# Moving the loads behind the top-k choice to GpSimd's queue, the gates' load to an earlier place, and writing GpSimd's long operations in parts

## The diff under test

The store of the group 1 choice moves from SP (behind value tile 10) to GpSimd, behind difference 11. The loads of `ki`, the store of the group 0 choice and the query loads into `qi` move from SP (value tiles 12 and 13) to GpSimd, behind difference 12, in a new function. The softmax part's gates are loaded before `nslope`, `sink` and everything after head 4, and not after the first band loads. Four kinds of GpSimd operation are written as 2 or 4 instructions over slices.

```diff
--- before.py
+++ after.py
@@ -1099,7 +1099,9 @@
         wait_row_stored(pool, k)
         v = value_place(plain, w_raw, k)
         previous = previous_place(k)[0:key_tile(k)[1]].rearrange("p (k n) -> p k n", k=4)
-        nc.gpsimd.tensor_tensor(v, previous, v, ALU.subtract).then_inc(v_done, 1)
+        for m in range(0, 4, 2):
+            ins = nc.gpsimd.tensor_tensor(v[:, m:m + 2], previous[:, m:m + 2], v[:, m:m + 2], ALU.subtract)
+        ins.then_inc(v_done, 1)
 
     def store_choice(sp, g):
         sp.wait_ge(sel_ready, CHOICE_ORDER.index(g) + 1)
@@ -1121,24 +1123,26 @@
             wait_keys_stored(sp)
             sp.wait_ge(row_read, 1)
             load_stick_keys(sp, scr, 0, first_keys, early_in["kc_in"][0])
-        elif k == 10:
-            store_choice(sp, 1)
         elif k == 12:
-            sp.wait_ge(sel_st, 16)
-            store_choice(sp, 0)
-            load_stick_keys(sp, scr, 1, ki, early_in["kc_in"][1])
             for part in range(2):
                 sp.dma_start(early_in["tail"][DH * part:DH * part + DH, :].bitcast(F32),
                              scr["k_c"][part, TAIL_HEAD, :, TAIL_FROM:]).then_inc(early_in["kc_in"][TAIL_HEAD], 16)
-        elif k == 13:
-            sp.wait_ge(sel_st, 16 * GROUPS)
-            for m in range(1, HEADS // 2):
-                load_query_pair(sp, scr["q_c"][1], early_in["queries"][1][m], m, early_in["q_in"][1][m])
         elif k == 14:
             for h in SPLIT_HEADS:
                 load_stick_keys(sp, scr, h, h_hi[:, h, :], early_in["kc_in"][h], FIRST_PIECE, TAIL_FROM)
             for m in (1, 2):
                 load_query_pair(sp, scr["q_c"][0], early_in["queries"][0][m], m, early_in["q_in"][0][m])
+
+    def load_behind_choice(pool):
+
+        pool.wait_ge(sel_st, 16)
+        pool.wait_ge(sel_ready, GROUPS)
+        wait_keys_stored(pool)
+        load_stick_keys(pool, scr, 1, ki, early_in["kc_in"][1])
+        store_choice(pool, 0)
+        pool.wait_ge(sel_st, 16 * GROUPS)
+        for m in range(1, HEADS // 2):
+            load_query_pair(pool, scr["q_c"][1], early_in["queries"][1][m], m, early_in["q_in"][1][m])
 
     def store(sp, u):
         kind, m, c = prods[u]
@@ -1226,8 +1230,11 @@
 
         for n in range(1, len(tiles) - 1):
             pool.wait_ge(w_hi_done, n)
-            nc.gpsimd.tensor_tensor(key_weights[:, n % 4, 1], w_raw[:], key_weights[:, n % 4, 0].bitcast(F32),
-                                    ALU.subtract).then_inc(w_lo_done, 1)
+            for k in range(0, KT, 2):
+                ks = slice(k, k + 2)
+                ins = nc.gpsimd.tensor_tensor(key_weights[:, n % 4, 1, ks], w_raw[:, ks], key_weights[:, n % 4, 0, ks].bitcast(F32),
+                                              ALU.subtract)
+            ins.then_inc(w_lo_done, 1)
 
 
         n = len(tiles) - 1
@@ -1252,6 +1259,10 @@
         nc.gpsimd.memset(previous_place(0)[0:1], 0.0).then_inc(v_zero, 1)
         for k in range(TILES - LATE - 1):
             difference(pool, k)
+            if k == 11:
+                store_choice(pool, 1)
+            elif k == 12:
+                load_behind_choice(pool)
 
     @block.tensor
     def _(pe):
@@ -1661,7 +1672,10 @@
 
         def multiply_gates(i):
             pool.wait_ge(share_done, i + 1)
-            nc.gpsimd.tensor_tensor(gates[i], gates[i], gate_share[:], ALU.mult).then_inc(gate_done, 1)
+            for c in range(4):
+                at = slice(2 * P * c, 2 * P * c + 2 * P)
+                ins = nc.gpsimd.tensor_tensor(gates[i][:, at], gates[i][:, at], gate_share[:, at], ALU.mult)
+            ins.then_inc(gate_done, 1)
 
 
         multiply_gates(0)
@@ -1896,6 +1910,7 @@
     loads += [(WUK_AFTER, "queries", at["q_raw"], scr["q_a"].rearrange("m p q -> p m q")), (None, None, None, None)]
     loads += [(None, "queries", at["wuk"][DH * side:DH * side + DH, side::2, :], t["w_uk"][side::2].rearrange("h d r -> d h r"))
               for side in range(2)]
+    loads.append((5, "gate", at["gate"], scr["gate"][:, :, 0:8, :].rearrange("g p c q -> p g c q")))
     loads += [(None, "band", at["nslope"], t["neg_slope"]), (None, "band", at["sink"], t["sinks"].partition_broadcast(P))]
     after = 4
     loads.append((after, "queries", at["wuv"], t["w_uv"]))
@@ -1906,8 +1921,7 @@
             loads += [(after, "band", at["kb"][DH * part:DH * part + DH, g, :, a:a + n].bitcast(F32),
                        scr["k_b"][part, :, :, c:c + n].rearrange("k d n -> d k n")) for a, c, n in pieces]
         if g == 1:
-            loads += [(after, "band", at["band"][1], t["band_distance"][1]),
-                      (5, "gate", at["gate"], scr["gate"][:, :, 0:8, :].rearrange("g p c q -> p g c q"))]
+            loads.append((after, "band", at["band"][1], t["band_distance"][1]))
     own, near = (scr["v_b"][a:a + n].rearrange("(g p) d -> p g d", g=GROUPS) for a, n in ((N_META, MINE), (N_META + NEAR_AT, P)))
     loads += [(after, "band", at["vb"][:, :, 1, :], own), (after, "band", at["vb"][N_META:NEAR, :, 0, :], near)]
     loads += [(after, "band", at["vb"][0:N_META, g, 0, :], scr["v_b"][0:N_META, :]) for g in range(GROUPS)]
@@ -2127,7 +2141,10 @@
             pool.wait_ge(w_in[i], 16)
             nc.gpsimd.tensor_copy(hi, raw).then_inc(w_hi_done, 1)
             pool.wait_ge(w_hi_done, i + 1)
-            nc.gpsimd.tensor_tensor(lo, raw, hi.bitcast(F32), ALU.subtract).then_inc(w_lo_done, 1)
+            for c in range(4):
+                at = slice(2 * P * c, 2 * P * c + 2 * P)
+                ins = nc.gpsimd.tensor_tensor(lo[:, at], raw[:, at], hi[:, at].bitcast(F32), ALU.subtract)
+            ins.then_inc(w_lo_done, 1)
 
     def wait_slot(engine, u):
```

## The computation

```python
h = rmsnorm(x, g_norm)
proj = jnp.einsum('btd,de->bte', h, w_in)      # 1024 -> 5064 columns, split among the mixers
# A: indexer scores, top 256 keys chosen for each query, softmax over the chosen latents
score = jnp.einsum('bqh,bqhs->bqs', wi * H_IDX ** -0.5, jax.nn.relu(jnp.einsum('bqhd,bsd->bqhs', qi, k_idx) * D_IDX ** -0.5))
_, idx = lax.top_k(jnp.where(admissible, score, -jnp.inf), k_sel)
# B: sliding window of two 64-frame chunks, with sinks
# C: stick-breaking attention, 8 heads
z = jnp.einsum('bqhd,bshd->bhqs', qb, k) * D_HEAD ** -0.5
sp = jnp.where(causal, jax.nn.softplus(z), 0.0)
a = jnp.exp(jnp.where(causal, z - lax.cumsum(sp, axis=3, reverse=True), -jnp.inf))
y_c = jnp.einsum('bhqs,bshd->bqhd', a, v)
y = jnp.concatenate([y_a * jax.nn.silu(g_a), y_b * jax.nn.silu(g_b), y_c * jax.nn.silu(g_c)], axis=-1)
out = rmsnorm(x + jnp.einsum('bte,ed->btd', y, w_out), final_norm_g)
```

## The kernel as it stood

| | |
|---|---|
| measured times | 636.97, 657.3, 658.15 us (median 657.3) |
| profiled execution | 639.53 us, span of its slowest core 637.7 us |
| PE busy in the span | 614.9 us (96%) |
| DVE, ACT, POOL busy | 422.4 (66%), 342.6 (54%), 107.9 us (17%) |
| granted TensorE clock | 0.997 of full speed (slowest core) |
| ScalarE's one wait for the softmax part's gates | 4.9 us |

### Profiler output for the unedited kernel

One profiled execution on the slowest core, in us unless ns is written; L12 is line 12 of the kernel. 1 busy time (PEld: TensorE's weight loads), 2 busy tenths in 40 slices (PEclk: granted clock), 3 DMA queues, 4 the chain that ended last, 5 costly groups with the idle time before them and its releaser, 6 DMA issues. The chain is left out here.

```text
span 637.7 us, 11635 instructions; the slowest of 8 cores (631.8 to 637.7 us)
## 1 busy us (share of the span) xinstructions
PE 614.9 (96%) x4443; PEld 547.0 (86%) x4443; DVE 422.4 (66%) x700; ACT 342.6 (54%) x661; POOL 107.9 (17%) x96
## 2 busy tenths in 40 slices
PE   8999999999999999999999999999979999999995
PEld 4999999999988989997888887888867889898774
DVE  5875665468547545999999975678846745444624
ACT  4665557378656543244453123766658647557612
POOL 0341223100011301012005242230031720000000
PEclk9999999999999999999999999999999999999998
DMA  8999997565452541332104869599951210001701
GB/s 202 298 256 278 268 264 185 150 154 161 117 130 82 124 115 54 114 115 79 55 1 106 181 162 224 117 220 222 185 188 34 100 34 2 2 1 38 293 1 66
DMA packets 80457, 85.79 MB, mean 135 GB/s; under 512 B 8865, under 2 KB 69857, under 8 KB 79250
## 3 DMA queue, kind: packets, MB, share of 16 engines
q1 hardware_dynamic: 77778, 77.87, 46.5%
q0 software_dynamic: 2480, 6.91, 3.5%
q10 hardware_dynamic: 144, 0.26, 0.1%
HBM read 61.47 MB, written 18.30 MB: 125 GB/s over the span
## 5 line engine op out<-in xcount | busy, mean ns | idle before, releaser
L134 PE MATMUL ps<-h_hi,key_weights 128*128 128x416 f32 (+1 forms) x320 | 86.2, 350 | 0.9 <-PEq L308 0.9
L1180 PE MATMUL ps<-key_weights,h_hi 128*128 128x512 f32 (+1 forms) x272 | 85.1, 394 | 0.0
L561 PE MATMUL ps<-h_hi 128*128 128x256 f32 (+1 forms) x240 | 69.5, 289 | 1.2 <-DVE h_lo L810 1.0
L561 PE MATMUL ps<-h_lo,h_hi 128*128 128x256 f32 (+1 forms) x240 | 68.2, 284 | 0.0
L561 PE MATMUL ps<-h_hi,h_lo 128*128 128x256 f32 (+1 forms) x240 | 67.3, 280 | 0.0
L1180 PEld LDWEIGHTS ps<-key_weights,h_hi 128*128 128x128 f32 (+1 forms) x272 | 49.5, 183 | 12.8 <-POOL key_weights L1243 0.3
L134 PEld LDWEIGHTS ps<-h_hi,key_weights 128*128 128x128 f32 x320 | 58.7, 188 | 1.4 <-issue 1.2
L1362 DVE TENSOR_SCALAR_CACHE_REDUCE plain_ki<-plain_first_keys,m_small 128x2064 f16<-128x2064 f32 x24 | 56.5, 2355 | 0.0
L1296 ACT ACTIVATE plain_qi<-m_row,m_small 128x1040 uint8<-128x1040 f32 x24 | 27.9, 1163 | 52.4 <-DVE m_small L1353 44.2
L134 PE MATMUL ps<-h_lo,key_weights 128*128 128x416 f32 (+1 forms) x160 | 55.9, 349 | 0.0
L1180 PE MATMUL ps<-key_weights,h_lo 128*128 128x512 f32 (+1 forms) x136 | 53.5, 393 | 0.0
(11 more groups left out here) (278 smaller groups left out, 1421.8 us busy)
## 6 DMA issues: line engine op xcount, KB each, us to landing
p_xt<-in_x SPq DMA_DIRECT2D x16, 512.0 KB, 8.4
plain_h_hi<-in_w_own SPq DMA_DIRECT2D x15, 512.0 KB, 8.3
plain_h_lo<-in_w_own SPq DMA_DIRECT2D x15, 512.0 KB, 8.3
s_k_c<-m_stage SPq DMA_DIRECT2D x32, 208.0 KB, 2.7
h_hi<-s_k_c SPq DMA_DIRECT2D x8, 516.0 KB, 16.8
key_raw<-in_w_key SPq DMA_DIRECT2D x8, 512.0 KB, 4.3
plain_h_lo<-in_w_out SPq DMA_DIRECT2D x8, 512.0 KB, 4.4
plain_h_lo<-plain_h_lo SPq DMA_DIRECT2D x16, 224.0 KB, 2.8
```

Of the source, the lines that this page charges most:

```text
L134: ins = nc.tensor.matmul(bank[:, 0:c1 - c0], w, h, start=k == 0 and j == 0, stop=k == KT - 1 and j == 2, skip_group_check=True)
L561: ins = nc.tensor.matmul(out, w, h, start=k == 0 and j == 0, stop=k == KT - 1 and j == 2)
L1180: ins = nc.tensor.matmul(out, h, w, start=k == 0 and j == 0, stop=k == KT - 1 and j == 2, skip_group_check=True)
```

## Measured

Run time stayed within half a per cent, up by 0.5%.

The ratio of the changed kernel's time to that of the kernel before is 1.005, with a 95% interval of 1.0026 to 1.0075: slower, by some 3 us. Its median is 641.13 us of 6 runs (before: 646.44 us of 6). In both programs the cores of one die or of both run at a lower granted clock in some executions, which is why the medians say otherwise; the ratios and times given from here on leave such runs out.

What follows compares the result with a forecast made beforehand. TensorE was taken as the bound, busy 614.9 of 637.7 us, so every new wait is paid in full. The terms, 639.5 + 3 − 2.5 − 0.5, gave about 639.5 us; predicted 640 us, range 632 to 659.

Steps and rivals of the forecast that it cites:

- The lateness of `ki`: At the seam: first choice's store, behind difference 11, lands at 380 to 383; `ki` arrives 2 to 4 us later, +3 us.
- The gates: End of the stick-breaking part: gates' load, issued about 6.7 us earlier, lands before ScalarE asks, ending TensorE's waits: −2.5 us.
- The parts: GpSimd's operations in parts: a little overhead, some room for VectorE, TensorE waits for neither: 0 to −1 us.

## Looking back

### Why the prediction was wrong

The forecast was no change: +3 us at the seam (where the projections end and the stick-breaking part begins), −2.5 us for loading the gates earlier, −0.5 us for GpSimd's operations in parts. Measured was a ratio of 1.005 (1.0026 to 1.0075), slower by some 3 us. That the forecast of 640 us lies near the median of 641.13 says nothing: its range, 632 to 659 us, is wide enough for a gain or a loss of this size. The steps that failed are the price of the move, which was too low and left out the clock, and the gain for the gates, which isn't there; a gain from the parts larger than forecast hid half of the loss. The main cause is the one that the forecast named: **the store of the first choice, moved behind difference 11 (the subtraction for value tile 11) on GpSimd, keeps the memory `ki`, where the first choice lies, occupied, so that TensorE waits up to 4.7 us for the keys of head 1 and then runs part of the next work at a lower clock.** With this store alone put back on SP (the sync engine) and all the rest of the change kept, the ratio is 0.9951 (0.9922 to 0.998), TensorE waits at most 1.60 us and no core's clock falls: the place of this one store is worth about 1% (1.005 / 0.9951), some 6 us.

- *The lateness of `ki` (+3 us for the move): right in its mechanism, too small as the move's whole price.* The forecast had the store go out near 375 us and the load arrive 2 to 4 us later than before. The store went out at 374.7 to 378.9 and landed in 3.0 to 4.3 us, the load was issued at 378.0 to 382.5. The longest wait went from 1.45 us (core 3) to 4.71 us (core 7), which is the forecast's 3 us from slowest core to slowest core; on one and the same core it grew by 3.2 to 4.7 us on the four that became the slowest. The price of the whole move is about 0.9%, some 6 us, as worked out below.
- *What the wait does to the clock: left out.* Granted was 2.4 GHz throughout on every core from 380 to 410 us before. After, four cores that had idled 3.16 to 4.71 us fell to 1.2 GHz (0.50 of full speed on the slowest core from 390 to 396 us; two matmuls of 512 columns took 1.05 us instead of 0.62), and the same work took them 1.5 to 2.9 us longer. With 16 matmuls more, whose results are thrown away, put ahead of the wait, all cores stayed at the full clock, and the work took 8.22 to 8.36 us as before. The Trainium skill ("TensorE: Matmul & The Clock Gate", in "What's actually happening") has the array at 1.2 GHz when idle and at 2.4 when busy; the trace agrees, with 0.50 and 1.00 of full speed as the two levels.
- *The gates (−2.5 us): wrong.* The forecast read 1.81 and 1.16 us of waiting from one core and took them as a gain of the kernel. On six of the other seven cores that wait was 0.25 us in the same execution, on the seventh 1.05. With the gates' load moved alone the ratio is 1.0 (0.9976 to 1.0025). Besides, with the move to GpSimd alone and the gates at their old place no core waited over 0.25 us for them either: SP issued that load at 446.2 to 456.8 us, against 448.5 to 458.4 before.
- *The parts (0 to −1 us): mis-sized.* Alone they give 0.9956 (0.9934 to 0.9978), 2.8 us. The forecast had it that TensorE waits for neither GpSimd nor VectorE there. For GpSimd that holds on core 3, whose page it had read, but on five other cores TensorE waited 0.3 to 1.1 us for GpSimd's last differences before, and on none with the parts alone; whether that is from the parts themselves or from everything ahead of them being earlier, no run separates. For VectorE, held up beside GpSimd, TensorE waited on core 3 too. An addition of 128 by 8 elements on VectorE took 2.34 us while GpSimd subtracted for 2.70 us, and 0.69 us beside an operation in parts, and TensorE's 1.22 us of waiting behind it went away. The Trainium skill ("SBUF — State Buffer", in "Who interferes with whom") says that VectorE with two inputs in SBUF and GpSimd reading there exclude each other for a whole instruction; the addition, with two such inputs, agrees: it ended at 505.40 us, GpSimd's subtraction at 505.37.
- *The early choice was not used.* In the changed kernel the second choice, the other thing that the load of `ki` has to wait for, was made at 374.3 us on the slowest core, and `ki` was issued at 380.5: 6.2 us that went into differences 11 and 12 and the landing of the first choice's store. With the parts alone, and all loads and stores on SP as before, `ki` goes out at 371.9 to 376.3 us and no core waits.
- *Landing times of `ki`: taken as unchanged.* `ki` landed in 5.9 to 7.4 us before and in 6.0 to 8.9 us after, beside loads that SP, freed from its waits, issued 5 to 10 us earlier. With those held back until `ki` had landed, it landed in 5.8 to 8.0 us and the ratio was 1.002 (0.9996 to 1.0044): a smaller part, and in the time not told apart from nothing.

As a sum: parts −0.44%, gates 0, so the move must cost about 0.9% (an estimate, 1.005 / 0.9956); alone it took 643.8 us twice, where the middle of 14 runs of the kernel before was 639.0. In the one profiled execution core 7 waited 4.71 us more and needed 2.86 us more at the lower clock, 7.6 us together, and its span grew by 6.0 us (632.9 to 638.9). What stays open is how the 0.9% of the measured time divides between the wait and the clock, since the time with the wait filled, 1.0031 (1.0002 to 1.006), isn't separated from 1.005.

### What to carry to other kernels

When a queue's work is moved to another engine, follow the memory that the transfer frees: a store that nobody waits for may be what a load must wait for, and behind the new engine's own work it comes late (376.2 us on GpSimd instead of 366.7 on the sync engine, on core 7). Read a wait on every core before it is booked as a gain, or before it is said that nobody waits. Where a new wait of TensorE lasts several microseconds, allow for a slow restart behind it (1.5 to 2.9 us here). And when GpSimd is off the critical path, ask whether its long operations hold VectorE up.

### What the runs showed of the hardware

- The length of the wait doesn't decide alone whether the clock falls. In the changed kernel it stayed full after waits up to 2.31 us and fell after 3.16; with SP's key and query loads held back until `ki` had landed it fell after 1.97 us and was full after 0.88; with the move alone two cores waited 3.09 and 3.08 us at the same place in the work, for a scan of VectorE, and the clock stayed full on the first and fell on the second (0.50 of full speed from 401 to 403 us).
- The store of the first choice, 516 KB, landed, when issued by GpSimd, in 3.0 to 4.3 us, where the one issued by SP, some 10 us earlier and beside the loads of head 0, took 6.0 to 7.7; the runs don't tell the engine from the moment. The store of the second choice, 260 KB, took 2.1 to 2.6 us when SP issued it just ahead of the load of `ki`, and 7.6 to 10.4 us when GpSimd issued it just behind that load. The Trainium skill ("DMA: Bandwidth & Descriptors", in "Issuing engines are not separate DMA queues") says that the issuing engines' transfers run on the same 16 DMA engines, so that another queue saves only the time of issuing; no run here isolates that saving.
